# First loads in order of need, and the first column group's products by groups of tokens, in a trunk layer on eight cores

**Profiler page.** How to read it: one execution, slowest core, us unless ns; L and a number is a source line. 1 busy time by engine, 2 the same in 40 slices (tenths; PEclk the granted TensorE clock), 3 DMA queues, 4 the chain that set the end, 5 groups by cost and what they waited for, 6 DMA issues and landing times.

```text
span 1258.6 us, 19957 instructions; the slowest of 8 cores (1241.3 to 1258.6 us)
## 1 busy us (share of the span) xinstructions
PE 1116.5 (89%) x7006; PEld 610.2 (48%) x7006; DVE 461.1 (37%) x992; ACT 387.8 (31%) x838; POOL 76.5 (6%) x141
## 2 busy tenths in 40 slices
PE   1399999999999989998999868888867999989998
PEld 0144434444434436555666534555534458546665
DVE  1331112312112466434445355566543235312211
ACT  2311110011110333333443446666564123311100
POOL 2000000000100000000000020111011000100000
PEclk9989999999999999999999878899977999989999
DMA  9972992045894103122143172200055905993211
GB/s 208 203 130 34 157 171 49 1 67 101 137 172 91 19 18 67 34 68 60 47 97 68 53 117 43 44 26 27 10 98 89 157 1 87 169 178 71 51 39 63
DMA packets 30451, 104.46 MB, mean 83 GB/s; under 512 B 7892, under 2 KB 17236, under 8 KB 21780
## 3 DMA queue, kind: packets, MB, share of 16 engines
q0 software_dynamic: 15920, 81.60, 38.7%
q1 hardware_dynamic: 14436, 21.59, 5.3%
HBM read 173.22 MB, written 11.55 MB: 147 GB/s over the span
## 4 chain that ended last, share of the span: by engine, by line
PE 72%; DMA 12%; ACT 7%; issue 4%; DVE 4%; POOL 1%; ACTq 0%; DVEq 0%; POOLq 0%
PE ps L836 13%; PE ps L914 9%; PE ps L1032 9%; PE ps L953 7%; PE ps L1339 7%; DMA wring<-f1w 6%; PE ps L973 5%; PE ps L1021 4%; DMA arena<-w_ada 4%; PE ps L1016 4%; PE ps L1275 3%; DMA wring<-f2w 2%; ACT arena L1628 2%; PE pst L1072 2%; PE ps L1353 2%
## 5 line engine op out<-in xcount | busy, mean ns | idle before, releaser
L836 PE MATMUL ps<-hh,wring 128*128 128x512 bf16 x1056 | 235.3, 383 | 15.4 <-DVE hh L1705 9.6
L1738 DVE TENSOR_TENSOR arena<-arena,ps 128x512 bf16<-128x512 f32 (+1 forms) x110 | 69.6, 634 | 306.4 <-PE ps L836 215.6
L836 PEld LDWEIGHTS ps<-hh,wring 128*128 128x128 bf16 x1056 | 102.6, 99 | 145.8 <-issue 27.9
L1426 ACT ACTIVATE arena<-ps 128x512 f32<-128x512 f32 (+1 forms) x110 | 60.9, 554 | 327.2 <-PE ps L836 231.2
L1032 PE MATMUL ps<-hh,wring 128*128 128x512 bf16 (+1 forms) x704 | 140.8, 350 | 3.4 <-ACT arena L1456 1.9
L953 PE MATMUL ps<-hh,wring 128*128 128x512 bf16 (+1 forms) x704 | 118.3, 331 | 7.0 <-DMA wring<-f2w 6.1
L914 PE MATMUL ps<-arena 128*128 128x512 bf16 x528 | 114.8, 379 | 0.0
L1032 PEld LDWEIGHTS ps<-hh,wring 128*128 128x128 bf16 x704 | 66.5, 100 | 62.7 <-issue 17.3
L953 PEld LDWEIGHTS ps<-hh,wring 128*128 128x128 bf16 x704 | 69.3, 99 | 55.5 <-issue 12.2
L914 PEld LDWEIGHTS ps<-arena 128*128 128x128 bf16 x528 | 51.4, 98 | 62.1 <-issue 0.4
L1021 PE MATMUL ps<-wring,hh 128*128 128x256 bf16 x576 | 72.7, 283 | 0.1
(11 more groups left out here) (240 smaller groups left out, 1291.1 us busy)
## 6 DMA issues: line engine op xcount, KB each, us to landing
arena<-w_ada POOLq DMA_DIRECT2D x18, 1024.0 KB, 17.3
wring<-w_ml POOLq DMA_DIRECT2D x14, 1024.0 KB, 8.7
wring<-f1w POOLq DMA_DIRECT2D x8, 1024.0 KB, 39.9
wring<-f2w POOLq DMA_DIRECT2D x8, 1024.0 KB, 14.9
arena<-w_mg POOLq DMA_DIRECT2D x6, 1024.0 KB, 25.3
arena<-f1w POOLq DMA_DIRECT2D x8, 704.0 KB, 21.2
arena<-f2w POOLq DMA_DIRECT2D x4, 1408.0 KB, 28.0
nC<-stage SPq DMA_DIRECT2D x16, 256.0 KB, 2.2
```

The costliest lines, as they stand in the source:

```text
L836: inst = E.matmul(ps[:, 0:n], wv[:, kc, j * 128:(j + 1) * 128], T.hh[:, g, kc, 0:n], start=(kc == 0), stop=(kc == KC - 1))
L1426: A.activation(out=T.sil[idx % 2][:, 0:n], in_=T.ps[2 * (idx % 3)][:, 0:n], func=AF.Silu).then_inc(S.sil, 1)
L1738: V.tensor_tensor(dst, T.sil[idx % 2][:, 0:n], T.ps[2 * (idx % 3) + 1][:, 0:n], ALU.mult).then_inc(S.mul, 1)
```

**Timings so far.**

| | us |
|---|---|
| time before, median of 3 (1254.92 to 1256.6) | 1255.08 |
| the profiled execution, its own time | 1259.64 |
| its span, slowest core (7) | 1258.6 |
| spans of the eight cores | 1241.3 to 1258.6 |
| PE busy, of the span | 1116.5 (89%) |
| DVE, ACT, POOL busy | 461.1, 387.8, 76.5 |
| chain that ended last: PE, DMA, ACT | 72%, 12%, 7% |

**Computes.**

```python
def adaln(cvec, w, b):
    m = jax.nn.silu(cvec) @ w + b
    return m.reshape(cvec.shape[0], N_MOD, D_MODEL)

def swiglu(h, w1, w3, w2):
    return (jax.nn.silu(h @ w1) * (h @ w3)) @ w2

def layer(x, mods, l, p, ctx):
    m = [mods[:, j][:, None, :] for j in range(N_MOD)]
    g = p['g_norm'][l]
    hh = rmsnorm(x, g[0]) * (1 + m[1]) + m[0]
    x = x + 0.5 * m[2] * swiglu(hh, p['ffn1_w1'][l], p['ffn1_w3'][l], p['ffn1_w2'][l])
    ...
```

**Modification.** SP loads the tokens of group 0 at once, and those of groups 1 and 2 only when the fourth block of `w_ada` has landed. POOL loads, in this order: `w_ada` block 0, block 2, the first column group of w1, `w_ada` block 1, block 3, the first column group of w3; then it waits for all the tokens before it loads the second column group and the further blocks of `w_ada`. The modulation of group 0 is done in two halves of four chunks, each when its pair of blocks (shift and scale) is there. The products of the first column group run by token groups: its four blocks for group 0, then for group 1, then for group 2. The norms of groups 1 and 2 stand between them: on ACT the squares behind SiLU 1 and 4 (counted from 0) and the root behind SiLU 2 and 5, on PE the sums behind products 2 and 5, on DVE scaling and modulation behind gated multiplications 2 and 5. Product 4 waits for group 1's tile, product 8 for group 2's. From the second column group on the order is as before. Left out of the diff are the two new semaphores, the loading helper, which now issues w1 or w3 alone, its calls in the second half step, and a count in a later wait.

```diff
...
@@ -531,6 +532,10 @@
+F1SEQ = [(fc, g) for g in range(3) for fc in range(4)] + [(fc, g) for fc in range(4, NFF) for g in range(3)]
 ADA_AT = {k: 3 + (k - 4) * 18 // 13 for k in range(4, 18)}
@@ -557,8 +562,11 @@
     Y.dma_start(out=T.gnorm[:], in_=I["g_norm"]).then_inc(S.ad_in, 16)
     c0 = 0
     for g in range(3):
+        if g == 1:
+            Y.wait_ge(S.aw0[3], 16)
         for x, o, n in xpieces(T, g, False):
-            Y.dma_start(out=x[:].rearrange("p k n -> p (k n)"), in_=I["xT"][:, c0:c0 + KC * n]).then_inc(S.xld[g], 16)
+            Y.dma_start(out=x[:].rearrange("p k n -> p (k n)"), in_=I["xT"][:, c0:c0 + KC * n]).then_inc(S.xldb if o else S.xld[g], 16)
             c0 += KC * n
     Y.dma_start(out=T.gat, in_=I["g_att"]).then_inc(S.a_in, 16)
...
@@ -649,9 +656,15 @@
         if cg >= 2:
             G.wait_ge(S.h3, 3 * (CG0[cg - 2] + CGS[cg - 2]))
-        pool_ffn_gate_load(k, "ffn1", I["f1w1"], I["f1w3"], cg)
-        while ada < 18 and ADA_AT[ada] < CG0[cg] + CGS[cg]:
+        if cg == 1:
+            G.wait_ge(S.xldb, 16)
+            G.wait_ge(S.xld[2], 16)
+        if cg:
+            pool_ffn_gate_load(k, "ffn1", I["f1w1"], cg, 0)
+            pool_ffn_gate_load(k, "ffn1", I["f1w3"], cg, 1)
+        while cg and ada < 18 and ADA_AT[ada] < CG0[cg] + CGS[cg]:
             pool_ada_load(k, ada)
             ada += 1
         if cg == 1 or cg == 4:
...
@@ -756,8 +770,11 @@
     G.affine_select(T.mneg[0][:], T.mneg[0][:], [[1, 128]], ALU.is_ge, NEG, base=0, channel_multiplier=-1).then_inc(S.pconst, 1)
     G.affine_select(T.mneg[1][:], T.mneg[1][:], [[-1, 128]], ALU.is_ge, NEG, base=0, channel_multiplier=1).then_inc(S.pconst, 1)
-    for b in range(4):
-        G.dma_start(out=T.gT[:, b * 4096:(b + 1) * 4096], in_=I["w_ada"][b]).then_inc(S.aw0[b], 16)
+    for i, b in enumerate((0, 2, 1, 3)):
+        G.dma_start(out=T.gT[:, b * 4096:(b + 1) * 4096], in_=I["w_ada"][b]).then_inc(S.aw0[i], 16)
+        if i % 2:
+            pool_ffn_gate_load(k, "ffn1", (I["f1w1"], I["f1w3"])[i // 2], 0, i // 2)
     pool_ffn1_loads(k)
     for b in range(4):
@@ -818,33 +835,33 @@
         E.matmul(ps[:, 0:n], T.onesb[:], sqv[:, 1, 0:n], start=False, stop=(i == 3)).then_inc(S.nss, 1)
-def pe_gate_products(k, cg, idx0, before):
+def pe_gate_products(k, i0, i1, before):
     T, S, E = k.T, k.S, k.nc.tensor
-    ncol = 128 * CGS[cg]
-    idx = idx0
-    for j in range(CGS[cg]):
-        for g, n in GROUPS:
-            before(idx)
-            for w in range(2):
-                slot, val = RING[("ffn1", cg, w)]
-                wv = kcview(T.ring[slot], ncol)
-                if j == 0 and g == 0:
-                    E.wait_ge(S.wr[slot], val)
-                ps = T.ps[2 * (idx % 3) + w]
-                for kc in range(KC):
-                    inst = E.matmul(ps[:, 0:n], wv[:, kc, j * 128:(j + 1) * 128], T.hh[:, g, kc, 0:n],
-                                    start=(kc == 0), stop=(kc == KC - 1))
-                inst.then_inc(S.h3 if w else S.h1, 1)
-            idx += 1
-        fc = CG0[cg] + j
-        for b in range(4, 18):
-            if ADA_AT[b] == fc - 1 and fc != 11:
-                pe_ada_turn(k, b)
-        for b in range(4, 18):
-            if ADA_AT[b] == fc:
-                pe_ada_rows(k, b)
-    return idx
+    for idx in range(i0, i1):
+        fc, g = F1SEQ[idx]
+        cg = max(c for c in range(6) if CG0[c] <= fc)
+        j = fc - CG0[cg]
+        before(idx)
+        for w in range(2):
+            slot, val = RING[("ffn1", cg, w)]
+            wv = kcview(T.ring[slot], 128 * CGS[cg])
+            if j == 0 and g == 0:
+                E.wait_ge(S.wr[slot], val)
+            ps = T.ps[2 * (idx % 3) + w]
+            for kc in range(KC):
+                inst = E.matmul(ps[:], wv[:, kc, j * 128:(j + 1) * 128], T.hh[:, g, kc, :], start=(kc == 0), stop=(kc == KC - 1))
+            inst.then_inc(S.h3 if w else S.h1, 1)
+        if idx == 2 or idx == 5:
+            pe_norm(k, (idx + 1) // 3, 512)
+        if g == 2:
+            for b in range(4, 18):
+                if ADA_AT[b] == fc - 1 and fc != 11:
+                    pe_ada_turn(k, b)
+            for b in range(4, 18):
+                if ADA_AT[b] == fc:
+                    pe_ada_rows(k, b)
 def pe_ada_rows(k, b):
@@ -875,14 +892,12 @@
 def pe_ffn1(k):
     T, S, E = k.T, k.S, k.nc.tensor
     g3 = T.gT[:, 0:11 * 1536].rearrange("p (f n) -> p f n", f=11)
-    idx, out = 0, 0
+    out = 0
     def before0(i):
-        if i == 0:
-            E.wait_ge(S.hh, 1)
-        elif i < 3:
-            E.wait_ge(S.hh, i + 1)
-        else:
+        if i in (0, 4, 8):
+            E.wait_ge(S.hh, i // 4 + 1)
+        if i >= 3:
             E.wait_ge(S.mul, i - 2)
     def before1(i):
@@ -893,8 +908,7 @@
             E.wait_ge(S.mul, i - 2)
     for hf in range(2):
-        for c in range(3):
-            idx = pe_gate_products(k, 3 * hf + c, idx, (before0, before1)[hf])
+        pe_gate_products(k, 33 * hf, 33 * hf + 33, (before0, before1)[hf])
         order = [(oc, g) for oc in range(8) for g in range(3)] if hf == 0 else [(oc, g) for g in range(3) for oc in range(8)]
         for n, (oc, g) in enumerate(order):
@@ -1360,19 +1374,18 @@
     E.wait_ge(S.vconst, 3)
     pe_norm(k, 0, 512)
-    pe_norm(k, 1, 512)
     scv = T.silu_c[:].rearrange("p (w kc) -> p kc w", w=2)
     E.wait_ge(S.ad_si, 1)
-    for b in range(4):
+    for i, b in enumerate((0, 2, 1, 3)):
         wv = kcview(T.gT[:, b * 4096:(b + 1) * 4096], 512)
-        E.wait_ge(S.aw0[b], 16)
+        E.wait_ge(S.aw0[i], 16)
         for j in range(4):
-            oc = b * 4 + j
+            c = 8 * (i % 2) + 2 * j
             for kc in range(KC):
-                inst = E.matmul(T.ps[0][:, 2 * oc:2 * oc + 2], wv[:, kc, j * 128:(j + 1) * 128], scv[:, kc, :],
+                inst = E.matmul(T.ps[i // 2][:, c:c + 2], wv[:, kc, j * 128:(j + 1) * 128], scv[:, kc, :],
                                 start=(kc == 0), stop=(kc == KC - 1))
-    inst.then_inc(S.ada, 1)
-    pe_norm(k, 2, 512)
+        if i % 2:
+            inst.then_inc(S.ada, 1)
     pe_ffn1(k)
     pe_mixer(k)
@@ -1397,6 +1410,19 @@
         inst.then_inc(S.nsq, 1)
+def act_norm_landed(k, g):
+    T, S, A = k.T, k.S, k.nc.scalar
+    A.wait_ge(S.nss, 4 * g)
+    pieces = xpieces(T, g, False)
+    for p, (x, o, w) in enumerate(pieces):
+        A.wait_ge(S.xldb if p else S.xld[g], 16)
+        for i in range(4):
+            inst = A.activation(out=T.sqb[i][:].rearrange("p (c n) -> p c n", c=2)[:, :, o:o + w], in_=x[:, 2 * i:2 * i + 2, :], func=AF.Square)
+            if p == len(pieces) - 1:
+                inst.then_inc(S.nsq, 1)
 def act_norm_root(k, j, n):
     T, S, A = k.T, k.S, k.nc.scalar
@@ -1427,12 +1453,18 @@
 def act_ffn1(k):
-    for fc in range(22):
-        for g in range(3):
-            act_silu(k, 3 * fc + g, 512)
-        for b in range(4, 18):
-            if ADA_AT[b] == fc:
-                act_ada(k, b)
+    T, S, A = k.T, k.S, k.nc.scalar
+    for idx, (fc, g) in enumerate(F1SEQ):
+        act_silu(k, idx, 512)
+        if idx in (1, 4):
+            act_norm_landed(k, (idx + 2) // 3)
+        if idx in (2, 5):
+            act_norm_root(k, (idx + 1) // 3, 512)
+        if g == 2:
+            for b in range(4, 18):
+                if ADA_AT[b] == fc:
+                    act_ada(k, b)
 def act_ffn2(k):
@@ -1668,10 +1700,9 @@
     A.wait_ge(S.ad_in, 48)
     A.activation(out=T.silu_c[:], in_=T.craw[:], func=AF.Silu).then_inc(S.ad_si, 1)
     A.wait_ge(S.vconst, 3)
-    for g in range(3):
-        A.wait_ge(S.xld[g], (16, 32, 16)[g])
-        act_norm_squares(k, g, g, False)
-        act_norm_root(k, g, 512)
+    A.wait_ge(S.xld[0], 16)
+    act_norm_squares(k, 0, 0, False)
+    act_norm_root(k, 0, 512)
     act_ffn1(k)
     for g in range(3):
         A.wait_ge(S.res, 24 + 8 * (g + 1))
@@ -1753,21 +1784,27 @@
     g3 = T.gT[:, 0:11 * 1536].rearrange("p (f n) -> p f n", f=11)
     out = 0
     for hf in range(2):
-        for f in range(11):
-            fc = 11 * hf + f
-            for g in range(3):
-                if hf == 1 and f == 0 and g == 0:
-                    V.wait_ge(S.o, 24)
-                dve_gated(k, 3 * fc + g, g3[:, f, g * 512:(g + 1) * 512], 512)
-            for b in range(4, 18):
-                if ADA_AT[b] == fc - 1 and f:
-                    dve_mods(k, b)
+        for idx in range(33 * hf, 33 * hf + 33):
+            fc, g = F1SEQ[idx]
+            f = fc - 11 * hf
+            if idx == 33:
+                V.wait_ge(S.o, 24)
+            dve_gated(k, idx, g3[:, f, g * 512:(g + 1) * 512], 512)
+            if idx in (2, 5):
+                n = (idx + 1) // 3
+                dve_norm_scale(k, n, n, False)
+                dve_norm_mod(k, n, n, 512, 0)
+            if g == 2:
+                for b in range(4, 18):
+                    if ADA_AT[b] == fc - 1 and f:
+                        dve_mods(k, b)
         for b in range(4, 18):
```

(42 more changed lines are left out.)

**Effect.** Run time went up by 1.6%.

The changed kernel takes 1278.78 us, median of 6 runs (1273.35 to 1399.27), against 1255.05 for the kernel before, measured beside it. The ratio is 1.0158, interval 1.0136 to 1.018: some 20 us slower. The profiled execution took 1279.8 us, its span is 1278.7.

A forecast was written before the change was run, and what follows sets the result against it. The head's chain of waits, ending at 109.3 us, was taken as the bound: 45 + 42 (twelve products) + 3 + 4 + 10 + 3 = 107 us, about 2 us gained, so 1253.3 us, range 1248.0 to 1258.0.

The forecast's parts named there:

- the worst way: Head: group 1's tokens land 4 us late and half clock follows each wait; head ends at 113 us, kernel 1259 us.
- The last of the first four blocks of `w_ada`: Head's loads: behind group 0 and four other weight loads it lands at 42 us; first product starts at about 45 us.
- The first product was to wait 3 us for w3: Head, first product: w3 shares the DMA engines with group 1's tokens and lands at about 51 us, a 3 us wait.
- Waits of 7 and 3 us for the tiles of groups 1 and 2: Between the head's products: PE waits 7 us behind group 1's norm and 3 us behind group 2's.
- Half clock once or twice, 2 to 4 us: Head: TensorE's clock at 0.50 after a wait, once or twice, costs 2 to 4 us.
- The head was to end at 107 us: End of the first column group's products: 107 us against 109.3 before, about 2 us gained.
- Behind the head the loads were to keep their order: After the first column group: loads keep their order relative to the products, so only how far 109.3 us moves counts.

**Why the prediction was wrong.**

The prediction said 1253.3 us, range 1248 to 1258, about 2 us gained, and gave 1259 us as the worst way. Measured were 1278.78.

The main cause of the loss is the clock of TensorE. The change puts a wait of 7 us between the fourth and the fifth product. Behind it TensorE restarts, and 4 to 5.5 us after it is back at full clock the granted clock of both cores of a pair falls to 0.81, for about 160 us. In the profiled execution three pairs of four fell. On core 5, which fell, three products take 12.71 us, on core 1, which did not, 10.47, and the part behind the products starts at 217.1 us instead of 198.8. The kernel's time is that of the slowest core, so one pair is enough. With the waits filled by 46 spare matmuls and the work otherwise the same, no core of the profile fell and the kernel took 1252.7 us, 0.24% under the kernel before; with the first wait alone filled, 1253.1 us.

The executions without a trace say the same by the spans and clocks of their cores. Three kernels have the 7 us wait behind the fourth product: the changed one, one without DMA at the restart and one without most of group 2's squares. All 15 of their executions have at least one fallen pair. Three other kernels have the new loads but not that wait (both waits filled, the first one filled, the order of the loads alone), and one of their 32 executions has one; the kernel before has one in 4 of 38. So the wait makes the rule of what is otherwise an exception.

The Trainium skill, "TensorE: Matmul & The Clock Gate", Part 1 on the HAM clock gate, tells of a limiter that takes a whole die to 13/16 of the clock once three cores of it run dense matmuls, and holds it while the load lasts. 13/16 is 0.81, so the level agrees with the trace. The rest does not: the kernel before ran dense matmuls on all eight cores at 1.00 from 100 to 240 us, here cores 2 and 3 fell while 0 and 1 of the same die stayed up, and the clock came back at 242 to 245 us in the midst of matmuls. The measurement decides.

Point by point. The head is the part up to the end of the first column group's twelve products.

- The last of the first four blocks of `w_ada`, the weight of the modulation, was to land at 42 us and the first product to start at 45: mis-sized. The block landed at 44.8 to 47.0 us on the eight cores, and the first products started at 48.3 to 50.5 us. On core 5 the weight loads behind the tokens ran at 161 to 165 GB/s, not at the 174 of a window of before, 6.4 instead of 6.0 us each, and group 0's tokens, loaded side by side with the first weights, landed at 16.5 us and not at 12.
- The first product was to wait 3 us for w3: it did not. On core 5 it started 5.5 us later than forecast, its eight matmuls with w1 took until 53.9 us, and w3 landed at about 53.4. So this error takes back part of the one above.
- Waits of 7 and 3 us for the tiles of groups 1 and 2: right, 6.97 and 3.50 us on core 1. So the loss did not come the worst way either, in which group 1's tokens were late.
- Half clock once or twice, 2 to 4 us: somewhat too low. On cores 0 and 1 the clock is at 0.50 behind both waits, and the first matmuls of all come 0.43 us apart instead of 0.22. Taking start, waits, norms and twelve products at 3.49 us from the measured end of the head leaves 4 to 5 us for it.
- The head was to end at 107 us: 109.1 and 111.1 us on cores 0 and 1, whose clock stayed up, against 109.3 before. The sum was too low by 2 to 4 us, but that alone would have given 1255 to 1257 us, inside the range.
- Behind the head the loads were to keep their order, so that only the move of its end counted: this is the step that failed. It prices the matmuls behind the head as before, at nothing more for the clock. The rows that this came from are of a kernel whose TensorE stopped for at most 2.8 us among these products. The change put a stop of 7 us there, and the granted clock afterwards was 0.81 instead of 1.00 for 160 us.

What was ruled out as a condition of the fall: DMA, since with no DMA from 64 to 88 us the clock fell at the same time (1282.28 us); ScalarE's squares, since without most of group 2's the clock fell too (1275.36 us); the new order of the loads, since alone it took 1260.05 us and no core fell.

What stays open is why one pair falls and another does not, and why a stop brings it in one place and not in another. In the profiles of the three kernels with the 7 us wait there are 12 pairs. Eight had both cores back at full clock within about 1.5 us of each other, and all eight fell; four were 2 us or more apart, and none did. But a stop of 7.6 us put into the kernel before brought no fall in its profile, although two pairs were back within 1 us (1266 us; two other executions took 1281 and 1285). And the kernel before itself starts its products behind a wait of 9.6 us, here on core 7:

```profile
65.60 43.71 PE L836 MATMUL ps<-hh,wring 128*128 128x512 bf16 x192 [9.64 <-DVE hh L1705]
```

Two of its pairs were back at full clock within 1.5 us there, and no core fell. What differs is that no dense products stand before that wait; whether this is the reason was not tried. So the nearness of the two restarts was only observed, and it can't be all.

**What to carry to other kernels.**

A stop of TensorE among dense products can cost more than its own length: count its wait, the half clock behind it, and the chance that a whole pair of cores runs at 0.81 for the next 160 us. When work is moved forward so that TensorE starts earlier, look for the waits that this opens between the products, and close them, by order or, as here, by spare matmuls (46 of them turned 1278.8 into 1252.7 us). Read the granted clock by core first: all cores run the same instructions, so a loss that only some of them show is not found in the chain of waits alone.

**What the runs showed of the hardware that was not expected.**

- A granted clock of 0.81, between the two levels of 0.50 (1.2 GHz) and 1.00 (2.4 GHz). It took cores in pairs (2 and 3, 4 and 5, 6 and 7 in one execution), both within 0.3 us, and lasted about 160 us (82.4 to 245 us on core 5), with TensorE busy when it began and when it ended.
- The length of the stop may matter, but does not decide alone: 7 us brought the fall on 8 of 12 profiled pairs, 7.6 us in the kernel before on none of 4, 3.5 us (the second wait alone) and 1.5 to 2.6 us (the order of the loads alone) on none of 4 each. In the last two the clock went to 0.50 behind the stop on cores 2 and 3 only.
- Token loads without conversion moved 294 GB/s with one weight load beside them (47 to 60 us on core 5), the converting ones alone 165. These rates count what is written; a converting load reads twice that, an estimated 330 GB/s, so the two read about equally fast.
